# Window-bias rows loaded by the POOL queue, and identity transposes in four pauses of TensorE

### What does this kernel compute?

```python
h = rms_norm_2(x, g_pre_mix) * (1.0 + sc1) + sh1      # sc1, sh1, gt1, ... = silu(c) @ w_ada + b_ada
z = h @ w_in                                          # cq, ckv, kr, qs, ks, vs, gates
g_a, g_b = sigmoid(gates)
o_a = mla_branch(cq, ckv, kr, ...)                    # 16 heads of 128 (+64 with rope)
o_b = swa_branch(qs, ks, vs, rel_bias, sinks)         # 32 heads of 64, window 128:
#   s = q @ k.T * 64**-0.5 ; s = where(mask, s + bias[head], NEG)
#   softmax with one sink per head ; o = p @ v
x = x + gt1 * rms_norm_2((g_a * o_a + g_b * o_b) @ w_o, g_post_mix)
h = rms_norm_2(x, g_pre_ffn) * (1.0 + sc2) + sh2
u = causal_dwconv(h @ w_up) ; y = (silu(u[:half]) * u[half:]) @ w_down
x = x + gt2 * rms_norm_2(y, g_post_ffn)
```

### What does the change do?

The 16 loads of bias pairs move from the SP queue to POOL's own queue. POOL waits for the last MLA softmax, loads the first two pairs, and then, after staging pair n (n from 1 to 14), waits for a free bias buffer and loads pair n + 1. The loads count on semaphores of their own. The loop of stagings is written out. Apart from that, TensorE makes 14, 36, 20 and 60 transposes of the identity ahead of its waits at four of the places where it waits for the next operand: ahead of `w_out`, of the second block's `w_in`, of `w_o` and of `w_up`. They write bank 6, which nothing reads at that point.

```diff
@@ SP queue
-            def window_bias(i, slot):
-
-                ada_piece(GT1, 0)(i, slot)
-                if slot >= 4:
-                    return
-                b = n_bias[0] % 2
-                n_bias[0] += 1
-                sp.wait_ge(bias_used, T.free(bias_used))
-                src = bass.AP(win_dram.tensor, i * (8 * TOEP) + 2 * slot * TOEP, [[1, P], [TOEP, 2], [1, BAND]])
-                sp.dma_start(bias[:, 2 * BAND * b:2 * BAND * (b + 1)].rearrange("p (e n) -> p e n", e=2), src)\
-                  .then_inc(bias_landed[b], 16)
-
-            sp.wait_ge(win_stored, 16)
-            sp.wait_ge(s_read, T.ready(s_read, N_B + MLA_H))
-            panels(4, W_IN2, C_G, upto(W_IN2, C_G + D), window_bias, free_bias_used=4,
-                   free_ada_done=4)
+            panels(4, W_IN2, C_G, upto(W_IN2, C_G + D), ada_piece(GT1, 0), free_ada_done=4)
@@ POOL
             pool.wait_ge(acc_free[1], credits["acc_free1"] + 16 + 4 + 4 + 6 + 8 + 1)
-            with T.loop(4, free_qk_transposed=4) as i:
-                for j in range(4):
-                    stage_swa(i, j)
+
+            def window_bias(pair):
+                b = pair % 2
+                pool.wait_ge(bias_used, T.free(bias_used))
+                src = bass.AP(win_dram.tensor, 2 * pair * TOEP, [[1, P], [TOEP, 2], [1, BAND]])
+                nc.gpsimd.dma_start(bias[:, 2 * BAND * b:2 * BAND * (b + 1)].rearrange("p (e n) -> p e n", e=2), src)\
+                    .then_inc(win_landed[b], 16)
+
+            T.skip(bias_used, N_B, "free")
+            pool.wait_ge(win_stored, 16)
+            pool.wait_ge(s_read, credits["s_read"] + N_B + MLA_H)
+            window_bias(0)
+            window_bias(1)
+            for n in range(SWA_H // 2):
+                stage_swa(n // 4, n % 4)
+                if 1 <= n < SWA_H // 2 - 1:
+                    window_bias(n + 1)
@@ VectorE, softmax
                 elif kind == "swa":
-                    dve.wait_ge(bias_landed[b], T.ready(bias_landed[b], 16))
+                    dve.wait_ge(win_landed[b], T.ready(win_landed[b], 16))
@@ TensorE
+            def keep_busy(n, bank):
+
+                for _ in range(n):
+                    pe.transpose(PS[:, bank, 0:P], ident[:], ident[:])
+
...
                 panel(start, before)
+            keep_busy(14, B_G)
             pe.wait_ge(acc_free[0], 1 + 16)
             pe.wait_ge(acc_free[1], 1 + 16)
             first_panel(lambda s, k: (QKV_A if k < 8 else QKV_B)[:, s, P * (k % 8):P * (k % 8 + 1)])
...
+            keep_busy(36, B_G)
             first_panel(lambda s, k: X[:, s, P * k:P * (k + 1)], lambda k: 0)
...
+            keep_busy(20, B_G)
+
             def o_step(slot):
...
+            keep_busy(60, B_G)
             pe.wait_ge(acc_free[0], 1 + N_PANELS)
             pe.wait_ge(acc_free[1], 1 + N_PANELS)
```

More of the change, by code:

```diff
@@ L235, in block_kernel @@
         bias_landed = [sem("bias_landed0"), sem("bias_landed1")]
+        win_landed = [sem("win_landed0"), sem("win_landed1")]
         bias_used = sem("bias_used")
@@ L1451, in _ @@
             panel(0, ("swa", 0), ("mla", 3), gate_mla, ADA_GT1)
-            with T.loop(3, **OUTP, **HEADS4, ready_bias_landed0=32, ready_bias_landed1=32, ready_bias_used=4,
+            with T.loop(3, **OUTP, **HEADS4, ready_win_landed0=32, ready_win_landed1=32, ready_bias_used=4,
                         ready_acc_free0=1, ready_acc_free1=1, ready_dve_step=8) as i:
```

### What does the profiler show before the change?

One profiled execution on the slowest core, in us unless ns is written; L12 is line 12 of the kernel. 1 busy time (PEld: TensorE's weight loads), 2 busy tenths in 40 slices (PEclk: granted clock), 3 DMA queues, 4 the chain that ended last, 5 costly groups with the idle time before them and its releaser, 6 DMA issues.

```text
span 1999.4 us, 30270 instructions
## 1 busy us (share of the span) xinstructions
PE 1921.9 (96%) x9674; PEld 1603.0 (80%) x9674; DVE 1360.1 (68%) x1838; ACT 1050.0 (53%) x1687; POOL 104.6 (5%) x181
## 2 busy tenths in 40 slices
PE   7999999999999999999889998999999999999998
PEld 5887887778787777777678777888888888888886
DVE  5677775667777745556777776777777776655555
ACT  5544545554445454446664444556656665544444
POOL 1000001101000013320000000000000000000000
PEclk9999999999999999999999998999999999999999
DMA  7788776578788854336557976577777766555554
GB/s 255 268 292 263 244 260 219 178 244 302 259 290 285 287 167 116 112 125 213 187 194 261 316 248 219 184 244 231 241 230 242 231 220 189 178 186 192 190 192 144
DMA packets 236729, 444.80 MB, mean 222 GB/s; under 512 B 14190, under 2 KB 110027, under 8 KB 235259
## 3 DMA queue, kind: packets, MB, share of 16 engines
q1 hardware_dynamic: 235242, 434.39, 66.0%
q0 software_dynamic: 1424, 9.63, 1.2%
HBM read 439.72 MB, written 4.24 MB: 222 GB/s over the span
## 4 chain that ended last, share of the span: by engine, by line
PE 83%; DVE 6%; ACT 4%; DMA 3%; issue 3%; SPq 1%; DVEq 0%; ACTq 0%
PE PS L1659 51%; PE PS L1969 16%; PE PS L1970 8%; DMA ada_raw<-in_w_ada 3%; PE PS L1690 1%; ACT w_hi L621 1%; DVE arena L1075 1%; PE PS L1748 1%; PE PS L1751 1%; DVE w_lo L1025 1%; PE PS L1734 1%; PE PS L1759 1%; DVE s_sb L1190 1%; PE PS L1688 1%; DVE smx L1198 0%
## 5 line engine op out<-in xcount | busy, mean ns | idle before, releaser
L1025 DVE TENSOR_TENSOR w_lo<-raw,w_hi 128x1024 fp32r<-128x1024 f32 x618 | 755.4, 1224 | 490.3 <-ACT w_hi L621 483.2
L1659 PE MATMUL PS<-w_hi,aT 128*128 128x512 f32 (+1 forms) x3264 | 1049.0, 395 | 16.8 <-ACT arena L757 7.8
L621 ACT ACTIVATE w_hi<-raw 128x1024 fp32r<-128x1024 f32 x618 | 653.6, 1059 | 654.1 <-PE PS L1659 431.9
L1659 PEld LDWEIGHTS PS<-w_hi,aT 128*128 128x128 f32 x3264 | 614.5, 189 | 158.4 <-issue 12.5
L1659 PE MATMUL PS<-w_lo,aT 128*128 128x512 f32 (+1 forms) x1632 | 635.3, 389 | 0.0
L1969 PE MATMUL PS<-aT,w_hi 128*128 128x512 f32 x1408 | 489.3, 394 | 0.3 <-DVE aT L1154 0.3
L1970 PE MATMUL PS<-aT,w_lo 128*128 128x256 f32 x1408 | 390.2, 277 | 0.0
L1659 PEld LDWEIGHTS PS<-w_lo,aT 128*128 128x128 f32 x1632 | 308.6, 189 | 58.8 <-issue 0.2
L1969 PEld LDWEIGHTS PS<-aT,w_hi 128*128 128x128 f32 x1408 | 264.0, 188 | 61.9 <-DVE aT L1154 0.5
L1075 DVE SCALAR_TENSOR_TENSOR arena<-ada_raw,silu_c,arena 128x1024 f32<-128x1024 f32 x192 | 246.5, 1284 | 42.2 <-DMA ada_raw<-in_w_ada 42.1
L1970 PEld LDWEIGHTS PS<-aT,w_lo 128*128 128x128 f32 x1408 | 264.3, 188 | 0.2 <-issue 0.2
(11 more groups left out here) (212 smaller groups left out, 1268.4 us busy)
## 6 DMA issues: line engine op xcount, KB each, us to landing
raw<-in_w_in SPq DMA_DIRECT2D x256, 512.0 KB, 4.1
ada_raw<-in_w_ada SPq DMA_DIRECT2D x192, 512.0 KB, 4.9
raw<-in_w_up SPq DMA_DIRECT2D x176, 512.0 KB, 3.5
raw<-in_w_down SPq DMA_DIRECT2D x88, 512.0 KB, 3.9
raw<-in_w_out SPq DMA_DIRECT2D x32, 512.0 KB, 5.3
raw<-in_w_o SPq DMA_DIRECT2D x32, 512.0 KB, 5.2
raw<-in_w_uq SPq DMA_DIRECT2D x18, 512.0 KB, 5.2
raw<-in_w_ukv SPq DMA_DIRECT2D x16, 512.0 KB, 4.2
```

The source lines that it names most:

```text
L621: nc.scalar.activation(w_hi[:, m % RING, :], raw[:, m % RING, :], ACT.Copy).then_inc(hi_ready, 1)
L1025: nc.vector.tensor_tensor(w_lo[:, m % RING, :], raw[:, m % RING, :], w_hi[:, m % RING, :].bitcast(F32), ALU.subtract).then_inc(lo_ready, 1)
L1659: mm = pe.matmul(dst, l, r, start=first and j == 0, stop=last and j == 2)
```

### How fast was the old version?

| what | value |
|---|---|
| median time of 3 runs | 1999.19 us (1998.39 to 2001.27) |
| the profiled execution: its time, its span | 2001.09 us, 1999.4 us |
| TensorE busy | 1921.9 us (96%) |
| VectorE, ScalarE, POOL busy | 1360.1, 1050.0, 104.6 us |
| granted clock, mean of the span | 0.988 |
| granted clock, 425 to 450 us (ahead of `w_out`) | 0.93 |
| granted clock, 530 to 555 us (ahead of the second block) | 0.86 |
| granted clock, 950 to 965 us (end of a windowed-attention panel) | 0.77 |
| granted clock, 1130 to 1160 us (ahead of `w_o`) | 0.94 |
| granted clock, 1236 to 1270 us (ahead of `w_up`) | 0.80 |

### Did it help?

Run time went down by 0.98%.

The changed kernel takes 1978.49 us (median of 4 runs, 1977.10 to 1984.85), the kernel before 2000.22 us (1998.39 to 2001.27). The ratio is 0.9902, 95% interval 0.9890 to 0.9914: 1% faster. The profiled execution of the changed kernel was the longest of the four (1984.85 us, span 1982.5 us; the others 1977.10 to 1979.11 us), so spans read from its trace are a few us above the median.

What follows compares the result with a forecast made beforehand. TensorE, busy 96% of the span, was taken as the bound; 12 us from the attention stage, less 1 at POOL, plus 6 from transposes made 17, about 18 with smaller waits: 1981 us, between 1971 and 1992.

Steps and rivals of the forecast that it cites:

- The chain from the held queue over late `w_ada` rows and a late softmax to TensorE's pauses: Windowed attention: weight queue held 81.0 us at bias loads, VectorE waits 29.8 us, TensorE 6.9 and 6.5 us.
- The gain in the stage of the windowed attention: 32-head windowed attention: freeing the weight queue returns 12 of 16 us of TensorE's waits and low clock.
- one more from smaller waits: Windowed attention stage: its smaller waits raise the summed gain from 17 to about 18 us.
- One us lost on POOL's first staging: Windowed attention: POOL stages the first pair later, behind the last MLA softmax, losing about 1 us.
- The feared delay of 1 us at each of the 16 pairs: Windowed attention: POOL waits for bias buffers between stagings, old pauses and low clock remain, giving 2015 us; slower had 0.06.
- Six us from the transposes of the identity in four pauses: Four TensorE pauses: faster transposes behind them could win 9.8 us, half their time; 6 counted.
- That they delay nothing: Four TensorE pauses of 2.11 to 7.79 us: the added transposes wait for nothing and end before the awaited data.
- Their mechanism: Behind the four pauses: added transposes win clock, halving awaited transposes of 3.27, 6.32, 3.57 and 6.47 us.
- The sum, 1981 us: Whole kernel: 12 - 1 + 6 = 17, about 18 us gained with smaller waits, giving 1981 us.

### Why was the prediction right, and which of its terms were not?

**The main cause.** The change makes the kernel 1% faster (1978.49 us against 2000.22, ratio 0.9902, 0.9890 to 0.9914) because SP's queue, which streams the weights, no longer stands behind bias loads that wait for a buffer. In the kernel before, the biases of four pairs of heads were put into the first four of a panel's eight slots (one weight chunk each), while buffers come free one pair per two slots; the SP queue waited 81.0 us in total at 14 of these loads. Its timeline in the kernel before:

```profile
920.07 0.37 SPq L437 DMA_DIRECT2D bias<-window_bias  x1
920.69 0.37 SPq L308 DMA_DIRECT2D raw<-in_w_in  x1
921.31 0.35 SPq L319 DMA_DIRECT2D ada_raw<-in_w_ada  x1
929.95 0.37 SPq L437 DMA_DIRECT2D bias<-window_bias  x1
930.57 0.37 SPq L308 DMA_DIRECT2D raw<-in_w_in  x1
```

From 921.31 to 929.95 us nothing is issued, then one weight chunk, and the queue stands again. The `w_ada` rows behind it come late, VectorE stands 29.8 us, its softmax is late, and TensorE pauses at each panel's end, 16.6 us in a stretch of 200; behind two of the four ends its clock falls as well (a mean of 0.83 and of 0.91 over 20 us each). With the loads on POOL and no transposes of the identity the kernel took 1980.25 us (0.9898 of the kernel before), and with the loads left in the SP queue but placed where their buffers are already free 1978.84 us (0.9896). So what cost time was the place of a waiting load in the queue, and both ways of taking the wait out of the weights' path recover it. Both also take out a single wait of 16.0 us for the last MLA softmax in that queue; no run separates the two, but TensorE did not pause in the trace during it nor before the first panel's end, 27 us later.

The Trainium skill says on its page "DMA: Bandwidth & Descriptors", section "Anatomy of one DMA — SWDGE (gpsimd) path", that the wait for a semaphore is done by the sequencer that issues the load; the traces agree: the wait stands on the SP queue before (81.0 us) and on POOL, which then issues the loads, after (83.1 us). The same page's section "Rules for kernel authors" says that spreading DMAs over several issuing engines does not help bandwidth and saves only issue time. The two runs agree as far as they go: once no load waited ahead of the weights, the kernel took 1980.25 us with the loads on POOL and 1978.84 us with them on SP.

**The prediction, point by point.**

- *The chain from the held queue over late `w_ada` rows and a late softmax to TensorE's pauses:* borne out. The waits of VectorE for `w_ada` and of TensorE for the exponentials vanished, and TensorE's idle time in 200 us fell from 16.6 to 1.9 us.
- *The gain in the stage of the windowed attention, 12 of 16 us (13 of TensorE's waits, 3 of its low clock), one more from smaller waits:* too small. Less the one us to be lost on POOL, the sum had 12 us net for this stage. From TensorE's first matmul behind its wait for `mod` to its first transposes ahead of `w_o` the stage fell from 403.4 to 382.8 us, 20.6 us. Nearly all that was listed came back, and more: the idle time was 16.6 us, of which 14.7 net went, and the low clock, by an estimate from its means, had cost 5 us and not 3.
- *One us lost on POOL's first staging:* right, 1.2 us, once, behind the last MLA softmax. The feared delay of 1 us at each of the 16 pairs did not come: TensorE has no other wait for POOL in this stage.
- *Six us from the transposes of the identity in four pauses:* this step failed. Put alone into the kernel before they gave 1998.51 against 1999.30 us, ratio 1.0011 (0.9991 to 1.0031), so the range allows a gain of at most 2 us. That they delay nothing was right: behind each group TensorE still waited in the changed kernel, 0.58, 0.33, 0.43 and 1.26 us. Their mechanism works too: the awaited transposes take 1.94 instead of 3.27 us, 3.84 instead of 6.32, 1.97 instead of 3.57 and 3.81 instead of 6.47. But the matmuls behind them came only 0.9, 2.0, 1.1 and 0.9 us sooner, in part because the next operand was not ready: 2.08 us of waiting at the last pause. There the clock also fell after all, in the first chunk of `w_up`, which took 5.28 instead of 3.73 us: 1.5 us lost for 0.9 won. Without these last 60 transposes the changed kernel was no slower (1976.37 us). That leaves 3.4 us in the traces, and this too is not seen over ten executions of the kernel with the transposes alone (1994.41 to 2011.02 us).
- *The sum, 1981 us:* 2.5 us above the 1978.49 measured, and that close by luck: a stage taken 8 us too small met transposes taken 6 us too large.

**What stays open.** The two traces of kernels with both the transposes and the bias loads on POOL show a `w_up` slower by 1.9% at a granted clock of 1.00 (992 matmuls in 350 us, else 1010 or 1011), some 9 us; the trace with the transposes alone and the three without any do not. Both slower traces are of the longest execution of their kernel (1984.85 and 1984.77 us); but the longest with the loads on POOL and no transposes (1985.99 us) had the quicker `w_up`. Whether the slower rate belongs to the transposes or to single executions, and whether it makes the long ones among the ten executions with the transposes alone, was not settled; no run isolates it.

### What carries over to other kernels?

A load that has to wait for a buffer holds all that stands behind it in its queue: look at the waits of the queue itself, and where they are for something other than the queue's own ring, move that load to the point where its buffer is free, or to a queue with nothing urgent behind it; both gave the same 1%. Filling a pause of TensorE with idle work kept its clock up here (0.93 to 1.00 ahead of `w_out`, 0.86 to 1.00 ahead of the second block), but it is worth no more than the readiness of the next operand allows: read the wait behind the pause first. When summing up a stage, count all of its idle time and every slow stretch behind a pause, not the largest waits alone, and measure small gains over many executions, not in one trace.

### What did the runs show of the hardware that was not expected?

At the pause ahead of `w_o` the clock may stay up without any filling. With the bias loads later in the SP queue TensorE idled 2.63 us and its 16 transposes still took 1.97 us at a granted clock of 1.00, while after an idle time of 2.62 us they took 3.57 us in the kernel before, and after 2.63 us they took 3.40 us with the loads on POOL and no filling. So the length of a pause alone does not tell, and a filled pause cannot be credited with the whole difference.

The same matmuls of `w_up` ran at two rates at full granted clock: matmuls of 391 to 394 ns on average in four traces and of 399 ns in two, about the same from the start of the stage to its end. What sets the rate is not known.
